# Merged small inputs, a head's first expert found and gathered alone, and the last two expert columns gathered as U, U, V, V, in an encoder block with expert retrieval on eight cores

**Profile.** The page is one execution under the profiler, slowest core; times in us unless marked ns, Lnnn a source line. Parts: engine busy times, 40 slices in busy tenths (PEclk is TensorE's granted clock), DMA queues, the critical chain, the costliest instruction groups (busy, mean ns, idle before and its releaser), DMA issues.

```text
span 255.9 us, 2996 instructions; the slowest of 8 cores (253.2 to 255.9 us)
## 1 busy us (share of the span) xinstructions
PE 153.7 (60%) x1146; PEld 88.9 (35%) x1146; DVE 143.1 (56%) x330; ACT 50.0 (20%) x103; POOL 67.8 (26%) x79
## 2 busy tenths in 40 slices
PE   6397999679975897899864552633333333433241
PEld 3156976457754674576432120000000000000000
DVE  1169549693897347614216998644545454444454
ACT  2223350602406014330123003000000000000020
POOL 4088730613307000000000750432323222200000
PEclk9999999959999597999999775555555555555555
DMA  6999999999999999999999799999999999999920
GB/s 170 292 302 364 323 340 341 333 327 328 345 358 335 350 341 341 325 346 329 343 340 327 260 292 295 353 338 339 328 346 346 338 323 356 343 330 344 301 95 20
DMA packets 9664, 80.27 MB, mean 314 GB/s; under 512 B 1385, under 2 KB 1833, under 8 KB 2354
## 3 DMA queue, kind: packets, MB, share of 16 engines
q1 hardware_dynamic: 4608, 46.16, 53.6%
q0 software_dynamic: 4736, 33.62, 39.2%
q10 hardware_dynamic: 306, 0.30, 0.4%
HBM read 79.95 MB, written 0.13 MB: 313 GB/s over the span
## 4 chain that ended last, share of the span: by engine, by line
DMA 44%; DVE 25%; PE 19%; issue 5%; ACT 3%; SPq 1%; POOL 0%; POOLq 0%; DVEq 0%; ACTq 0%
DMA experts<-peer_uv,ids 28%; DMA skT<-skt 9%; PE PS L814 8%; DVE acc L521 6%; DMA slot<-ada 6%; DVE experts L718 3%; PE PS L800 3%; DVE win_lo L527 2%; PE PS L870 2%; PE PS L792 2%; DVE hT_lo L565 2%; PE PS L999 2%; DVE wsel L721 1%; ACT hT_hi L409 1%; ACT ht L405 1%
## 5 line engine op out<-in xcount | busy, mean ns | idle before, releaser
L999 PE MATMUL PS<-experts,wsel 128*32 128x256 f32 x256 | 34.6, 634 | 63.9 <-DVE wsel L721 63.9
L357 POOL DMA_INDIRECT experts<-peer_uv,ids x32 | 30.5, 952 | 108.9 <-DVE ids L683 56.8
L718 DVE CUSTOM_DVE_ANT_0 experts<-experts,PS 128x1024 f32<-128x1024 f32 x32 | 39.1, 1221 | 35.1 <-DMA experts<-peer_uv,ids 35.1
L999 PEld LDWEIGHTS PS<-experts,wsel 128*32 128x32 f32 x256 | 6.5, 140 | 91.9 <-DVE wsel L721 91.9
L345 POOL TENSOR_TENSOR win_lo<-slot,win_hi 128x1024 fp32r<-128x1024 f32 x8 | 20.0, 2502 | 35.0 <-ACT win_hi L394 34.9
L814 PE MATMUL PS<-win_hi,hT_hi 128*128 128x512 f32 x48 | 23.0, 480 | 8.0 <-DVE win_lo L527 7.6
L870 PE MATMUL PS<-slot,csilr 128*32 128x256 f32 x256 | 19.9, 466 | 6.5 <-DMA slot<-wmid 6.5
L471 ACT ACTIVATE act_w<-dots 128x1 f32<-128x1 f32 x32 | 6.5, 203 | 85.2 <-DVE dots L718 85.2
L521 DVE SCALAR_TENSOR_TENSOR acc<-slot,csil,acc 128x512 f32<-128x512 f32 x28 | 21.1, 752 | 1.0
L814 PE MATMUL PS<-win_lo,hT_hi 128*128 128x512 f32 x48 | 21.4, 446 | 0.0
L814 PE MATMUL PS<-win_hi,hT_lo 128*128 128x512 f32 x48 | 21.2, 441 | 0.0
(11 more groups left out here) (184 smaller groups left out, 196.1 us busy)
## 6 DMA issues: line engine op xcount, KB each, us to landing
slot<-wmid SPq DMA_DIRECT2D x11, 2048.0 KB, 22.9
slot<-win SPq DMA_DIRECT2D x8, 1280.0 KB, 37.6
slot<-ada SPq DMA_DIRECT2D x4, 2048.0 KB, 32.3
slot<-wmid SPq DMA_DIRECT2D x2, 1024.0 KB, 21.2
hn<-x SPq DMA_DIRECT2D x2, 512.0 KB, 5.6
skT<-skt SPq DMA_DIRECT2D x1, 512.0 KB, 24.3
experts<-peer_uv,ids POOLq DMA_INDIRECT x32, 24.2
const<-table SPq DMA_DIRECT2D x1, 378.0 KB, 9.3
```

The source lines that it names most:

```text
L357: pool.indirect_dma_start(expert(n), None, peer_uv, bass.IndirectOffsetOnAxis(ap=ids[:, n:n + 1], axis=0))\
L718: dve.tensor_tensor_reduce(out=u, in0=u, in1=PS[:, 2048:3072], scale=1.0, scalar=0.0, op0=ALU.mult, op1=ALU.add, accum_out=dots[:, n:n + 1 ...
L999: last = mm(quad(2, 0, j), wsel3[:, n, :], expert_v(n)[:, QC * j:QC * j + QC], start=n == 0, stop=n == GATHERS - 1)
```

**Starting point.**

- time, median of 3 runs: 257.27 us (257.17 to 257.29)
- the profiled execution's own time: 257.7 us
- its span, slowest core (6): 255.9 us
- spans of the cores: 253.2 to 255.9 us
- busy, share of the span: PE 153.7 us (60%), PEld 88.9 (35%), DVE 143.1 (56%), ACT 50.0 (20%), POOL 67.8 (26%)
- moved by DMA: 80.27 MB in 9664 packets, mean 314 GB/s

**Reference program.**

```python
h = normalize(x) * (1 + scale1) + shift1            # scale, shift, gate: silu(c) @ w_ada + b_ada
p = h @ w_in + b_in                                 # [fourier 256 | q 768 | k 768 | v 768]
mix = concat[fourier_mixer(p), dilated_attention(rope(q), rope(k), v)] @ w_out + b_out
x = layer_norm(ALPHA * x + (1 + gate1) * mix) * ln1_gain + ln1_bias
h = normalize(x) * (1 + scale2) + shift2
# PEER: 8 heads, 16 of 128 x 128 = 16384 experts for each token and head
q = (h @ w_peer_q).reshape(tokens, 8, 2, 64)
sub = einsum('thpc,hpkc->thpk', q, peer_subkeys)    # two halves p of 128 sub-scores
sv, si = top_k(sub, 16)
cand = sv[:, :, 0, :, None] + sv[:, :, 1, None, :]  # 16 x 16 sums
top_v, top_pos = top_k(cand, 16)                    # expert id = si[0] * 128 + si[1]
gates = softmax(top_v)
act = gelu(einsum('ced,cd->ce', peer_u[ids], h))    # u: 1024 values per expert
y = einsum('ce,ced->cd', gates * act, peer_v[ids])  # v: 1024 values per expert
out = layer_norm(ALPHA * x + (1 + gate2) * y) * ln2_gain + ln2_bias
```

**Patch.** In three parts.

**Inputs.** `x` is laid out so that both halves come in one transfer with 8 KB per partition. `table`, `small`, `pos` and `xq` become one tensor `pack` (1072 values per partition, the padding zeros) and one transfer, issued second on SP. `w_fourier` is laid into its block form on the host, zeros included, and comes with `chan` in one transfer of 2 KB per partition on ACT's queue; POOL's clear and its four DMAs go. All who waited for `small`, `pos`, `table` or `xq` wait for `pack`.

**First expert.** The expert with the highest sum of a head is that of the highest sub-score of either half. After the first `first8`, DVE copies the two leading indices (`lead`) and makes the id of column 16 b; the gather of that column waits for it alone, those of the next seven wait for the batch as before. DVE reads the sub-scores in PSUM; ACT's copies to `subs` go.

**Last columns.** Columns 30 and 31 are gathered as four transfers of 0.5 MB out of `peer_uv` seen as rows of 4 KB: U of 30, U of 31, V of 30, V of 31, into the same slots. DVE waits for U as before, PE for the V's own semaphores. Their ids are doubled (and 1 added for V) by two more instructions of DVE.

```diff
+K_TABLE, K_SMALL, K_POS, K_XQ, K_END = 0, T_END + 4, T_END + M_END + 6, T_END + M_END + 14, T_END + M_END + 14 + QC
 SLOTS = 9
 GATHERS = 2 * TOPK
-HALF = TOPK // 2
+IDS_AT = (0, 1, 8, 16, 17, 24)
+LATE = 2
 LOW_DVE = 512
-def peer_encoder(nc, x, xq, pos, small, rows, open_rows, in_bias, table, chan, ada1, win, wmid, w_fourier, skt,
+def peer_encoder(nc, x, pack, rows, open_rows, in_bias, chan, ada1, win, wmid, skt,
                  peer_uv, out):
...
         def _(sp):
-            for t in range(2):
-                sp.dma_start(hn3[:, t, :], x[t]).then_inc(in_x[t], 16)
-            sp.dma_start(smalls[:, :], small).then_inc(in_small, 16)
-            sp.dma_start(poss[:, :], pos).then_inc(in_small, 16)
-            sp.dma_start(const[:, :], table).then_inc(in_table, 16)
+            sp.dma_start(hn[:, :], x).then_inc(in_x, 16)
+            sp.dma_start(packed[:, :], pack).then_inc(in_pack, 16)
...
         def _(pool):
-            pool.memset(wfd[:, :], 0.0).then_inc(wf_zero, 1)
             pool.memset(qz[:, :], 0.0).then_inc(qz_zero, 1)
-            pool.wait_ge(wf_zero, 1)
-            for g in range(4):
-                h0 = (g % 2) * 64
-                pool.dma_start(wfd3[h0:h0 + 64, g // 2, h0:h0 + 64], w_fourier[g]).then_inc(in_wf, 16)
...
-            for n in range(GATHERS):
-                if n % HALF == 0:
-                    pool.wait_ge(ids_ok, n // HALF + 1)
+            for n in range(GATHERS - LATE):
+                if n in IDS_AT:
+                    pool.wait_ge(ids_ok, IDS_AT.index(n) + 1)
                 if n >= SLOTS:
                     pool.wait_ge(pe_y, n - SLOTS + 1)
                 pool.indirect_dma_start(expert(n), None, peer_uv,
                                         bass.IndirectOffsetOnAxis(ap=ids[:, n:n + 1], axis=0))\
                     .then_inc(in_expert[n % SLOTS], 16)
+            half_rows = peer_uv.rearrange("e (two d) -> (e two) d", two=2)
+            pool.wait_ge(late_ok, 1)
+            for i in range(LATE):
+                n = GATHERS - LATE + i
+                pool.wait_ge(pe_y, n - SLOTS + 1)
+                pool.indirect_dma_start(expert_u(n), None, half_rows,
+                                        bass.IndirectOffsetOnAxis(ap=late_ids[:, i:i + 1], axis=0))\
+                    .then_inc(in_expert[n % SLOTS], 16)
+            for i in range(LATE):
+                pool.indirect_dma_start(expert_v(GATHERS - LATE + i), None, half_rows,
+                                        bass.IndirectOffsetOnAxis(ap=late_ids[:, LATE + i:LATE + i + 1], axis=0))\
+                    .then_inc(in_late_v[i], 16)
         @block.scalar
         def _(act):
             act.dma_start(bias_row[0:1, :], in_bias).then_inc(in_bias_row, 16)
             act.dma_start(rows4[0:4, :], rows).then_inc(in_rows, 16)
             act.dma_start(row_open[0:4, :], open_rows).then_inc(in_open, 16)
-            act.dma_start(chans[:, :], chan).then_inc(in_stage, 16)
-            act.dma_start(xqs[:, :], xq).then_inc(in_xq, 16)
-            act.wait_ge(in_small, 32)
+            act.dma_start(wf_chan[:, :], chan).then_inc(in_stage, 16)
+            act.wait_ge(in_pack, 16)
             act.activation(csil[:, :], smalls[:, M_C:M_C + 8], ACT.Silu).then_inc(csil_ok, 1)
...
             for b in range(2):
-                act.wait_ge(pe_sub, b + 1)
-                for s in range(2):
-                    act.activation(subs4[:, s, b, :], bank(SUB[b][s], 0, NK), ACT.Copy).then_inc(sub_ok, 1)
-            for b in range(2):
                 act.wait_ge(topv_ok, b + 1)
...
             for t in range(2):
-                dve.wait_ge(in_x[t], 16)
+                dve.wait_ge(in_x, 16)
                 normalise_tile(t)
...
                 link(dve.tensor_reduce(key_id[:, :], o3, AX.X, ALU.add))
-                link(dve.scalar_tensor_tensor(ids[:, 16 * b + r0:16 * b + r0 + 8], key_id[:, 0:8], float(NK),
-                                              key_id[:, 8:16], ALU.mult, ALU.add), ids_ok)
+                link(dve.scalar_tensor_tensor(ids[:, 16 * b + r0 + skip:16 * b + r0 + 8], key_id[:, skip:8], float(NK),
+                                              key_id[:, 8 + skip:16], ALU.mult, ALU.add), ids_ok)
             sub_x = subx[:, :].rearrange("p (n k) -> p n k", n=4)
             for b in range(2):
                 n0, r = 32 * b, slice(16 * b, 16 * b + 16)
-                dve.wait_ge(sub_ok, 2 * b + 2)
-                halves = [(subs4[:, s, b, :], sub_x[:, 2 * b + s, :], sv[:, n0 + 16 * s:n0 + 16 * s + 16],
+                dve.wait_ge(pe_sub, b + 1)
+                halves = [(bank(SUB[b][s], 0, NK), sub_x[:, 2 * b + s, :], sv[:, n0 + 16 * s:n0 + 16 * s + 16],
                            si[:, n0 + 16 * s:n0 + 16 * s + 16]) for s in range(2)]
                 first8(halves)
+                link(dve.tensor_copy(lead[:, :], si[:, n0:n0 + 32].rearrange("p (s a) -> p s a", s=2)[:, :, 0]))
+                link(dve.scalar_tensor_tensor(ids[:, 16 * b:16 * b + 1], lead[:, 0:1], float(NK), lead[:, 1:2],
+                                              ALU.mult, ALU.add), ids_ok)
                 sums(b, cand8[:, :], 8)
...
                 experts_of(b, 8, tpos[:, 16 * b + 8:16 * b + 16], TOPK)
+            last_ids = ids[:, GATHERS - LATE:GATHERS]
+            dve.tensor_scalar(late_ids[:, 0:LATE], last_ids, 2.0, None, ALU.mult)
+            link(dve.tensor_scalar(late_ids[:, LATE:2 * LATE], last_ids, 2.0, 1.0, ALU.mult, ALU.add), late_ok)
             for b in range(2):
...
                 pe.wait_ge(wsel_ok, n + 1)
-                expert_in(pe, n)
+                if n < GATHERS - LATE:
+                    expert_in(pe, n)
+                else:
+                    pe.wait_ge(in_late_v[n - GATHERS + LATE], 16)
                 for j in range(NJ):
...
     wmid = np.ascontiguousarray(np.stack(mats).reshape(6, 2, 4, 128, D).transpose(0, 1, 3, 2, 4)).reshape(12, 128, -1)
+    wf_chan = np.zeros((128, 512), np.float32)
+    for g in range(4):
+        h0 = (g % 2) * 64
+        wf_chan[h0:h0 + 64, 128 * (g // 2) + h0:128 * (g // 2) + h0 + 64] = w_fourier[0, g]
+    wf_chan[:, 256:512] = channel_table()
     skt = np.ascontiguousarray(peer_subkeys[0].transpose(1, 3, 0, 2)).reshape(128, PH * NK)
-    shared = {"small": small, "rows": rows, "open_rows": open_rows, "in_bias": in_bias, "chan": channel_table(),
-              "ada1": ada1, "win": win, "wmid": wmid, "w_fourier": np.ascontiguousarray(w_fourier[0]), "skt": skt,
+    shared = {"rows": rows, "open_rows": open_rows, "in_bias": in_bias, "chan": wf_chan,
+              "ada1": ada1, "win": win, "wmid": wmid, "skt": skt,
               "peer_uv": np.ascontiguousarray(np.concatenate([peer_u[0], peer_v[0]], 1))}
     in_maps = []
     for core in range(NCORES):
         token = (OWN * core + np.arange(S)) % S
         own = slice(OWN * core, OWN * core + OWN)
-        xr = np.ascontiguousarray(x[0][token].reshape(2, 128, D))
+        xr = np.ascontiguousarray(x[0][token].reshape(2, 128, D).transpose(1, 0, 2)).reshape(128, 2 * D)
         xq = np.ascontiguousarray(x[0, own].reshape(OWN, NJ, QC).transpose(1, 0, 2)).reshape(128, QC)
         pos = np.ascontiguousarray(np.concatenate(
             [positions[0][token].reshape(2, 128).T, np.tile(positions[0, own], NJ)[:, None]], 1))
-        in_maps.append({"x": xr, "xq": xq, "pos": pos, "table": constant_table(core), **shared})
+        pack = np.zeros((128, K_END), np.float32)
+        pack[:, K_TABLE:K_TABLE + T_END] = constant_table(core)
+        pack[:, K_SMALL:K_SMALL + M_END] = small
+        pack[:, K_POS:K_POS + 3] = np.ascontiguousarray(pos, np.int32).view(np.float32)
+        pack[:, K_XQ:K_XQ + QC] = xq
+        in_maps.append({"x": xr, "pack": pack, **shared})
     nc = bacc.Bacc("TRN2", target_bir_lowering=False, num_devices=NCORES)
-    names = ["x", "xq", "pos", "small", "rows", "open_rows", "in_bias", "table", "chan", "ada1", "win", "wmid",
-             "w_fourier", "skt", "peer_uv"]
+    names = ["x", "pack", "rows", "open_rows", "in_bias", "chan", "ada1", "win", "wmid", "skt", "peer_uv"]
     args = [nc.dram_tensor(n, in_maps[0][n].shape, mybir.dt.from_np(in_maps[0][n].dtype), kind="ExternalInput").ap()
```

More of the change, by code:

```diff
@@ L82, in peer_encoder @@
         bias_row = at("bias_row", STAGE + 1216, AW + FW)
-        wfd = at("wfd", STAGE + 2240, 256)
-        chans = at("chans", STAGE + 2496, 256)
+        wf_chan = at("wf_chan", STAGE + 2240, 512)
+        wfd, chans = wf_chan[:, 0:256], wf_chan[:, 256:512]
         win_hi = [at(f"win_hi{q}", SLOT[2 * q], 2 * 2 * AW, f32r) for q in range(4)]
@@ L107, in peer_encoder @@
         rowq, row_open = new("rowq", R_END), new("row_open", R_OPEN_END)
-        xqs, x1, gate1, gate2, tq, hq = (new(n, QC) for n in ("xqs", "x1", "gate1", "gate2", "tq", "hq"))
+        x1, gate1, gate2, tq, hq = (new(n, QC) for n in ("x1", "gate1", "gate2", "tq", "hq"))
         ht = at("ht", top[0] - 5 * QC, 2 * 2 * S)
@@ L117, in peer_encoder @@
         qz = new("qz", NH * OWN)
```

(12 more changed lines are left out.)

31 lines of the change are left out of this document (13 added, 18 removed).

**Forecast.** The prediction took the DMA stream, with its start, its interruption and what follows its last byte, to bound the kernel. Terms 0.6 + 1.2 + 1.86 = 3.7 us took 257.27 to 253.6 us, range 252.3 to 255.7.

**Effect.** Change in run time: -1.2%.

The changed kernel takes 254.12 us (253.37 to 254.52), the kernel before in the same comparison 257.18. The ratio is 0.9882, interval 0.9861 to 0.9902: 3.0 us faster, between 2.6 and 3.6. The forecast was 253.6, in 252.3 to 255.7. The total fits; its three terms do not, and the rest of this document is mostly about that. A few executions on record in the slower state (one die over 1% longer at a lower clock, or over 1.5% above the kernel's fastest) are left out of all ratios and means.

What follows compares the result with a forecast made beforehand.

Steps and rivals of the forecast that it cites:

- Start, 0.6: Merged inputs raise the DMA rate from 2 to 8 us: 0.6 us saved, bounds -0.2 to +1.3.
- The waits that I called hidden: Start: DVE's wait for both halves of x is hidden, and its front work still ends ahead of ada's use.
- Middle, 1.2: Between weights and gathers: an earlier first gather fills the DMA hole near 139 to 145 us, saving 1.2 us.
- the 1.9, and the 1.6 to be filled: Middle: the hole loses 1.9 us of the whole DMA; 1.6 us remains from the earlier gather's data on.
- How much of 1.6 arrives at the end: Middle: between nothing and all of the filled hole reaches the end; 1.2 us taken, lateness being partly evened out.
- rival (b): The late DMA engine decides: start and hole give 0.4 us together, only the end pays, 255.1 us; chance 0.2.
- End, 1.86: Last columns as U, U, V, V: work between last landing and PE's start is done ahead, saving 1.86 us.
- The bound of a half as dear as a whole: End: a half gather takes as long as a whole one, 3.1 us, costing +6.2 us.
- rival (d): Slower: each half gather takes nearly a whole one's 3.1 us, in all +2.5 us, 259.8; chance 0.05.
- rival (c): The end does not pay: halves land together or each costs 0.5 us beyond its bytes, 255.6 us; chance 0.1.

Runs made afterwards that it cites:

- first_only: The kernel before with only the first expert's id made early and the sub-scores read in PSUM: 0.6 us faster (0.1 to 1.2).
- no_first: The changed kernel without the early id, scores still read from PSUM: ratio 0.9879 to the kernel before, against 0.9882 for the changed kernel.
- fourier_only: The kernel before with only w_fourier laid into chan's transfer, POOL's four transfers and clear gone: +0.4 us (-0.2 to +0.8).
- late_four: The changed kernel with the last four columns gathered in halves, all U then all V: ratio 0.9864 to the kernel before, against 0.9882.
- best_try: The kernel before with x in one, pack, PSUM scores and U, U, V, V halves; w_fourier by POOL, no early id: ratio 0.9877.
- pack_only: The kernel before with only table, small, pos and xq merged into one SP transfer: 0.9 us faster (-1.6 to -0.2).

**Why the prediction was right or wrong.**

**What bounds the kernel** was right: the stream of the DMA. 338 and 339 GB/s over the gathers before and after, and nothing but its start, its hole and its tail moved the time.

**Start, 0.6: the term was mis-sized.** It measured 1.6 (1.1 to 2.1; mean span 1.4). I had costed rate, from 240 GB/s in 2 to 8 us, and rate gave an estimated 0.4. What I left out is that the small transfers also spread the sixteen engines: the last one was 2.4 us behind at `ada`, 1.0 after, and each wait is for the last. The waits that I called hidden were hidden (`csil` at 9.55, `ada` still used later).

**Middle, 1.2: this step failed.** The working up to the issue held: first gather 2.3 us earlier alone (2.5 said), PSUM scans not dearer to speak of (two MAX8 0.50 for 0.49). Three things behind it did not. The size of the hole: the 1.9, and the 1.6 to be filled, were read on core 6, which has the largest hole of the eight; their mean is 1.1, and 0.8 to 1.1 us were filled. The step "How much of 1.6 arrives at the end", where I took three quarters because the lateness is "partly evened out over 30 gathers": the gathers even out nothing (2.4 us at the fifth, 2.5 at the 29th). It is the hole itself that evens it out, since the early engines wait there for the late one; so what fills the hole gives the last engine less. That is rival (b)'s mechanism, for this term alone, and not in its full form: `first_only` gives 0.6 us (0.1 to 1.2), mean span 0.5. And I had added the parts as if independent, although the start brings the scores forward into the same hole: in the changed kernel `no_first` finds 0.

The Trainium skill (DMA: Bandwidth & Descriptors, Latency and other measured facts) calls engines 7 and 15 usually slower and guesses at GpSimd's descriptor rings. The trace agrees that single engines trail, by 2.9 us here, but the lag is there among SP's weight transfers from 20 us on, long before the first gather, and merged inputs bring it to 1.6. In `fourier_only`, where GpSimd issues no transfer at all before the gathers, it is 3.6. No run here shows an engine's number.

**End, 1.86: right in mechanism, between 0.9 and 1.8 in size.** From the last landing to the end 1.7 to 1.8 us went, on every core. The U of column 31 was 4.0 us ahead on the slowest core and 2.5 to 2.9 on the others, where 3.1 was said. The bound of a half as dear as a whole, and with it rival (d), is refuted by `late_four`, and so is rival (c)'s 0.5 us for each half: the four halves more than in the changed kernel cost 0.1 +- 0.2. A cost under 0.1 us each cannot be excluded. The Trainium skill (DMA: Bandwidth & Descriptors, Anatomy of one DMA — SWDGE (gpsimd) path) has a fixed 2.0 us in each GpSimd transfer; by that the four transfers that `late_four` has more than the kernel before would cost an estimated 8 us in series. The runs do not bear that out for queued transfers: with 24 us of queue ahead of them `late_four` is 3.5 us faster.

The sum, 3.7, came to 3.0 because a term too small (the start, by 1.0) and a term too large (the middle, by 0.6 to 1.2) offset each other. That the total fell into the range is in part luck.

**What stays open.** Which of the merged inputs removes the lateness, and why it takes all of them: `x` and `pack` together were profiled only in `best_try`'s slowest execution. And how much of the start's 1.6 is the lateness: the last engine's landings carry the scores with them, but `pack_only` gains 0.9 us (mean span 1.2) with a lag of 2.5 us. Profiles of one execution each do not settle this.
